# Row buffers of the routed experts: from two shared ones to three lanes, with earlier loads

## The edit

There are three lanes of rows: one-tile places take the two tiles of `gates[:, 1]` in turn (counted over one-tile places alone), two-tile places have `gates[:, 0]`. Each lane has a semaphore. A load waits for the last place in its own lane. `gates[:, 1]` holds the normed rows before, until they are scattered to DRAM. With these lanes no place has its own predecessor in its lane, so all rows, from place 2 on, are asked for ahead of the weights of the place before.

```diff
+def rows_lane(p):
+    return 2 if tiles_of(p) == TT else sum(1 for i in range(p) if tiles_of(i) == 1) % 2
 def rows_in(p):
-    return stored(p)
-def same_rows_buffer(p):
-    for q in range(p - 1, -1, -1):
-        if tiles_of(p) == TT or tiles_of(q) == TT or q % 2 == p % 2:
-            return q
-    return -1
+    return 16 * sum(2 if paired(i) else 1 for i in range(p + 1) if rows_lane(i) == rows_lane(p))
+def same_rows_lane(p):
+    return max([q for q in range(p) if rows_lane(q) == rows_lane(p)], default=-1)
...
-        s_rows = [sem("rows_in_even"), sem("rows_in_odd")]
+        s_rows = [sem("rows_in_single0"), sem("rows_in_single1"), sem("rows_in_wide")]
...
         def rows_buffer(p):
-            return xg[:, 0:TT, :] if tiles_of(p) == TT else xg[:, p % 2:p % 2 + 1, :]
+            lane = rows_lane(p)
+            return gates[:, 0] if lane == 2 else gates[:, 1, lane:lane + 1, :]
...
-                q = same_rows_buffer(p)
+                q = same_rows_lane(p)
                 if q == 0:
                     used(gate_up_at(0, 0, 0))
                 elif q > 0:
...
-            def rows_load_early(p):
-                if p < POSITIONS and same_rows_buffer(p) < p - 1:
+            def rows_ahead(p):
+                if p < POSITIONS and same_rows_lane(p) < p - 1:
                     rows_load(p)
-            def rows_load_late(p):
-                if p < POSITIONS and same_rows_buffer(p) == p - 1:
+            def rows_behind(p):
+                if p < POSITIONS and same_rows_lane(p) == p - 1:
                     rows_load(p)
...
-                    pe.wait_ge(s_rows[p % 2], rows_in(p))
+                    pe.wait_ge(s_rows[rows_lane(p)], rows_in(p))
```

More of the change, by code:

```diff
@@ L411, in program @@
         normed_rows = gates[:, 1]
-        xg = gates[:, 0]
         heT2 = mixT[:, 2].rearrange("p a k t -> p (a k t)")[:, 2 * QK * SEQ:4 * QK * SEQ].rearrange("p (a k t) -> p a k t", a=2, k=QK)
@@ L561, in rows_load @@
                         sp.dma_start(v[64 * h:64 * h + 64, 0, 0:512],
-                                     xs_rows[r:r + 64, 512 * h:512 * h + 512]).then_inc(s_rows[p % 2], 16)
+                                     xs_rows[r:r + 64, 512 * h:512 * h + 512]).then_inc(s_rows[rows_lane(p)], 16)
                     return
-                sp.dma_start(v, xs_rows[r:r + n * P, :].rearrange("(t p) d -> p t d", p=P)).then_inc(s_rows[p % 2], 16)
-            def rows_load_early(p):
-                if p < POSITIONS and same_rows_buffer(p) < p - 1:
+                sp.dma_start(v, xs_rows[r:r + n * P, :].rearrange("(t p) d -> p t d", p=P)).then_inc(s_rows[rows_lane(p)], 16)
+            def rows_ahead(p):
+                if p < POSITIONS and same_rows_lane(p) < p - 1:
                     rows_load(p)
-            def rows_load_late(p):
-                if p < POSITIONS and same_rows_buffer(p) == p - 1:
+            def rows_behind(p):
+                if p < POSITIONS and same_rows_lane(p) == p - 1:
                     rows_load(p)
@@ L598, in _ @@
                 if p > 0:
-                    rows_load_early(p + 1)
+                    rows_ahead(p + 1)
                 for i in range(4):
@@ L606, in _ @@
                         rows_load(0)
-                        rows_load_early(1)
+                        rows_ahead(1)
                 for g, n in down_parts(p - 1):
@@ L616, in _ @@
                         outputs_store(p - 2)
-                rows_load_late(p + 1)
+                rows_behind(p + 1)
                 if not paired(p):
```

## The program it belongs to

```python
def hier_moe(h, w_rg, b_rg, w_re, b_re, w_gate, w_up, w_down):
    ...
    combine = jnp.sum(jax.nn.one_hot(expert_id, MOE_EXPERTS, dtype=F32) * e_w[..., None], axis=-2)
    out = jnp.zeros_like(h)
    for e in range(MOE_EXPERTS):
        he = jax.nn.silu(h @ w_gate[e]) * (h @ w_up[e])
        out = out + combine[..., e:e + 1].astype(h.dtype) * (he @ w_down[e])
    return out
```

## The kernel as it stood

| | |
|---|---|
| time, median of 3 runs | 1640.57 us (1640.31 to 1650.87) |
| the profiled execution's own time | 1648.3 us |
| its span | 1646.5 us |
| PE busy | 1537.3 us, 93% |
| POOL busy | 1273.3 us, 77% |
| q1, the queue of SyncE's transfers | 314.34 MB, 58.8% of the DMA engines' span |
| DMA in the window 1250 to 1600 us | 117.12 MB, mean 335 GB/s |

### Its profile

How to read it: one execution, slowest core, us unless ns; L and a number is a source line. 1 busy time by engine, 2 the same in 40 slices (tenths; PEclk the granted TensorE clock), 3 DMA queues, 4 the chain that set the end, 5 groups by cost and what they waited for, 6 DMA issues and landing times.

```text
span 1646.5 us, 22007 instructions
## 1 busy us (share of the span) xinstructions
PE 1537.3 (93%) x7044; PEld 1169.7 (71%) x7044; DVE 707.7 (43%) x1316; ACT 720.2 (44%) x887; POOL 1273.3 (77%) x1513
## 2 busy tenths in 40 slices
PE   7989999999989989899999999999999889799966
PEld 5767877788877767777788877878775456376625
DVE  3996844301037977834200057175554211112225
ACT  4544543544436544534444445555422213145423
POOL 6997898999989997959899999977653425268823
PEclk9999999999999999999999999999999999899987
DMA  6753454677755543535677665644357989789980
GB/s 217 216 171 121 134 154 142 208 220 219 214 174 155 160 146 114 150 120 165 194 219 216 185 205 165 204 142 149 115 204 261 343 301 335 288 317 347 373 339 26
DMA packets 95429, 334.62 MB, mean 203 GB/s; under 512 B 11136, under 2 KB 15760, under 8 KB 94256
## 3 DMA queue, kind: packets, MB, share of 16 engines
q1 hardware_dynamic: 90752, 314.34, 58.8%
q10 hardware_dynamic: 3440, 14.93, 2.6%
q0 software_dynamic: 1152, 4.19, 0.7%
HBM read 323.17 MB, written 21.78 MB: 210 GB/s over the span
## 4 chain that ended last, share of the span: by engine, by line
POOL 51%; PE 28%; issue 15%; DMA 3%; DVE 2%; POOLq 1%; ACT 1%; SPq 0%; DVEq 0%; ACTq 0%
POOL w_lo L1832 51%; PE bank L681 7%; PE bank L1188 5%; PE bank L1242 4%; PE bank L1185 3%; PE bank L1208 3%; DMA gates<-rows_by_expert 2%; PE bank L1257 2%; PE bank L1281 1%; DMA outputs_by_expert<-xn 1%; POOLq L1827 1%; DMA raw<-outputs_by_expert,tiny 0%; PE bank L710 0%; PE bank L1083 0%; PE bank L1228 0%
## 5 line engine op out<-in xcount | busy, mean ns | idle before, releaser
L1832 POOL TENSOR_TENSOR w_lo<-raw,w_hi 128x256 fp32r<-128x256 f32 x1416 | 1069.5, 796 | 139.2 <-ACT w_hi L1418 138.6
L681 PE MATMUL bank<-w_hi,hT 128*128 128x512 f32 x2240 | 714.6, 401 | 35.5 <-POOL w_lo L1832 13.9
L1418 ACT ACTIVATE w_hi<-raw 128x1024 fp32r<-128x1024 f32 x356 | 377.1, 1059 | 521.7 <-DMA raw<-in_stream 266.5
L681 PEld LDWEIGHTS bank<-w_hi,hT 128*128 128x128 f32 x2240 | 416.8, 191 | 138.2 <-POOL w_lo L1832 23.0
L681 PE MATMUL bank<-w_lo,hT 128*128 128x512 f32 x1120 | 442.3, 395 | 0.0
L1839 POOL TENSOR_TENSOR w_lo<-arena,w_hi 128x1024 fp32r<-128x1024 f32 x80 | 189.6, 2387 | 162.0 <-ACT w_hi L1418 161.7
L681 PEld LDWEIGHTS bank<-w_lo,hT 128*128 128x128 f32 x1120 | 213.2, 190 | 47.0
L1418 ACT ACTIVATE w_hi<-arena 128x1024 fp32r<-128x1024 f32 x80 | 84.0, 1056 | 79.9 <-PE bank L1188 40.0
L992 PE MATMUL bank<-w_hi,mixT 128*128 128x512 f32 x352 | 111.5, 399 | 6.1 <-DVE mixT L2251 5.3
L681 PE MATMUL bank<-w_hi,mixT 128*128 128x512 f32 x288 | 91.7, 399 | 3.9 <-POOL w_lo L1832 2.5
L2243 DVE SCALAR_TENSOR_TENSOR arena<-bank,tiny,arena 128x256 f32<-128x256 f32 x44 | 21.1, 483 | 156.5 <-ACT arena L1574 140.3
(11 more groups left out here) (389 smaller groups left out, 1908.8 us busy)
## 6 DMA issues: line engine op xcount, KB each, us to landing
raw<-in_stream SPq DMA_DIRECT2D x356, 512.0 KB, 3.6
arena<-in_experts SPq DMA_DIRECT2D x192, 512.0 KB, 6.9
rows_by_expert<-in_blank ACTq DMA_DIRECT2D x56, 128.0 KB, 3.2
arena<-in_stream SPq DMA_DIRECT2D x10, 512.0 KB, 12.2
gates<-rows_by_expert SPq DMA_DIRECT2D x3, 1024.0 KB, 10.9
outputs_by_expert<-xn SPq DMA_DIRECT2D x3, 1024.0 KB, 7.9
bias_skewed<-bias_windows SPq DMA_DIRECT2D x4, 512.0 KB, 5.4
outputs_by_expert<-in_blank ACTq DMA_DIRECT2D x4, 512.0 KB, 4.6
```

What stands on the lines that cost most here:

```text
L681: mm = pe.matmul(LIN[t][:, :], lhs[:, a, k0 + k, t * P:(t + 1) * P], w[:, k, :], start=(k0 + k == 0 and n == 0), stop=(k0 + k == nk - 1 an ...
L1418: act.activation(w_hi[:, s, :], src, ACT.Copy).then_inc(s_hi, 1)
L1832: part = nc.gpsimd.tensor_tensor(w_lo[:, i, c], raw[:, i, c], w_hi[:, i, c].bitcast(F32), ALU.subtract)
```

## Forecast, written ahead of the run

The prediction took TensorE's three waits for two-tile rows, 24.2 us in the expert stage, to lie on the path. 1640.6 - 30 (waits and clock loss) + 5 (new waiting) gave about 1615 us, 8 times in 10 between 1607 and 1627 us.

## Measured

Run time stayed within half a per cent, down by 0.47%.

The changed kernel takes 1640.77 us (median of 20 runs, 1630.60 to 1646.96) against 1648.04 us of the kernel before in its 20 runs: a ratio of 0.9953, with a 95% interval of 0.9935 to 0.9971. That is about 7.7 us (0.0047 x 1648), where some 25 us were forecast. The kernel before was at 1640.57 us in the three runs known ahead; the ratio is the number to go by.

What follows compares the result with a forecast made beforehand.

Steps and rivals of the forecast that it cites:

- the waits for the rows are on the path and end with the earlier load: At the three two-tile places, TensorE's 24.2 us waiting for rows is on the path; asking earlier gains over the 11 us transfer.
- all three waits should go, 30 us with the clock: At the three two-tile places, 24.2 us of row waits and about 2 us clock loss behind each go, together 30 us.
- the 1 to 2 us of new waiting per place left for late weights: At each two-tile place, first weight quarters come roughly when needed, leaving 1 to 2 us of new waiting, 5 us in all.
- the clock loss behind each wait comes back: Behind each of the three row waits, products run slow as the granted clock falls; about 2 us each would be regained.
- The way to a slower kernel: Early 1 MB of rows delays one-tile places' weights in the queue, giving about 1645 us; chance of over 1% slower 0.03.

## Afterwards

### Why the prediction was wrong

**The main cause.** The wait for the rows of the two-tile places was not the only one at that spot: behind it, unseen, lay ScalarE's wait for the first weights of the same place. (A bank is one of the two buffers into which TensorE transposes rows; ScalarE and VectorE read it and so free it. The split makes a high and a low part of a weight quarter.) ScalarE works in program order and had the split of those weights between the first and the second bank of rows. With the rows early, it stood at weights that had not landed (7.53 us at the second place) with full banks behind it, and TensorE stopped at the transposes again, now for want of a free bank and no longer for want of rows. Its waits there fell from 24.2 us only to 16.6 us, which is the size of the result (7.7 us, ratio 0.9953). With the split put behind the reading of the banks, and nothing else altered, the changed kernel took 1627.95 us against 1648.63 us, a ratio of 0.9864, about 22 us: most of the 25 us that had been forecast. The same order alone in the kernel before cost 0.74%, so the gain belongs to the two together. In the traces the stretch of the routed places is 296.6 us before, 289.6 us with the new buffers alone, 307.4 us with the new order alone and 279.0 us with both. The Trainium skill, "PSUM — Partial Sum Buffer", section "Engine vs sequencer instructions", states that ScalarE's, VectorE's and GpSimdE's queues are strict FIFO. The trace of the changed kernel agrees, with a bank read at 1360.38 us that had been filled by 1354.3 us.

**Right: the waits for the rows are on the path and end with the earlier load.** All 24.2 us of waiting for that transfer are gone from the changed kernel, and the stretch from the down product of the expert computed for all tokens to the first product of place 13 fell from 296.6 to 289.6 us.

**Wrong: all three waits should go, 30 us with the clock.** Only 7.6 of the 24.2 us went. Taking away the releaser that came last does not take away the wait; the next releaser is the price that stays. In the trace before, the first weights were split right after the first bank, without idle time. That showed only that they had landed by then, but the time from their request to their landing tells the rest: the first quarter landed 1.3 us behind the rows and 0.4 us before ScalarE came to it, at each of the three places. In the changed kernel the split at the second place started 12.3 us after the end of the same gate activation of ScalarE (that of place 3), against 13.6 us in the kernel before: only 1.3 us sooner, with ScalarE's order still putting three banks behind it.

**Wrong: the 1 to 2 us of new waiting per place left for late weights.** The lateness was foreseen, its size and its place were not. It was counted where the products of the two-tile place need the weights, when TensorE has finished the one-tile place. There it would have cost 3.0 us a place: that is what remained with the new buffers and the banks read first (9.0 us in all). Through ScalarE's order it struck earlier, with four transposes and the last products of the one-tile place still to do, and came to 5.5 us a place (16.6 / 3).

**Wrong: the clock loss behind each wait comes back.** The forecast took off about 2 us a place for slow products behind the waits. The granted clock fell behind the new waits as it had behind the old: it was 0.66 over the 10 us in which the first of them ends. In the kernel before, the down product behind the three waits took 4.90, 5.67 and 5.90 us in place of 3.58 us, which is 1.3, 2.1 and 2.3 us too much. In the changed kernel the paired product and the first quarter's product behind it took 6.1, 6.8 and 7.2 us in place of 4.8 us, again 1.3, 2.0 and 2.3 us too much. So nothing of this term was gained.

**The way to a slower kernel came about in a small part.** The fear was that the earlier 1 MB of rows would push the weights of the one-tile places back in the same queue and hold these places. It did not hold them: their products show no wait for weights in this stretch of the changed kernel. But at the first two-tile place its own first weights landed 14.0 us after the end of ScalarE's gate activation of place 0, against 12.0 us in the kernel before, and the time to its first product fell by only 0.1 us (26.2 to 26.1 us).

**Open.** What earlier weights would be worth is not settled. Their lateness fits a full queue: the DMA engines have a share of 1.02 to 1.03 while they are under way, and at the second place of the changed kernel the quarters land one behind another, about 1.3 us each. With the 1 MB store of older outputs asked for behind them they came about 3 us sooner, but the gain could not be read, since VectorE then waited 10.08 us for the late store and held the banks in its turn.

### What to carry to other kernels

Before a wait is priced at its full length, look for what else the waiting engines do between this wait and the work behind it, and ask when each of those inputs would have come: an input that shows no wait may have no slack either, and the time from its request to its landing tells how much (0.4 us here). Where an engine reads banks that another fills, put its waits for far-off data behind the readings, or in the order in which the data really come; when a load is moved, the consumers' program order has to move with it.

### What was not expected of the hardware

How unevenly TensorE's clock answers to short stands. After TensorE had stood 5.0 us at the second place of the changed kernel, eight matmuls took 3.61 us, nearly twice 1.87 us, with a granted clock of 0.50 from 1360 to 1365 us: the lower of its two levels (1.2 and 2.4 GHz). In the changed kernel with ScalarE reading all banks before it splits weights, it stood 3.13 us ahead of the first two-tile place and the first quarter's product then took 3.02 us, with a granted clock of 1.00 from 1260 to 1300 us; it stood 2.95 us ahead of the second, and the same product took 4.61 us, with 0.91 from 1350 to 1370 us. So the shorter of the two stands cost more than the longer. In the kernel before with this order of ScalarE, a stand of 2.25 us was followed by 4.5 us for that product, some 14 us after the longer stand for the rows had ended and behind products at full speed (1.87 us).
